# Encoder block on eight cores: memory, orders, loads and queues between the projections and the first channel mixer

## What was changed

It does six things. The Toeplitz copies take four values of t for 256 channels at once, out of a pair of PSUM banks. The convolution starts with the last quarter of the channels, its results go to two buffers in place of four, and `s_y` has a layout in which a store writes long runs; a load by token then consists of up to three DMAs of 512 B pieces. Ring loads and the WO load are issued during the convolution. Tiles 0 and 1 have their attention in the convolution, tile 2 in prep, tiles 3 to 5 in the step stage, which has 51 steps and wider spaced chains; qkv loads before the first window go on ScalarE's queue. Units 8 to 24, the first window's weights, are cast by GpSimd's queue from f32 straight into the ring and then stored to DRAM as bf16 for the later windows. In the windows the last down blocks are ordered by token tile and the result of the second half is taken out in two parts.

```diff
+    def tz_copy(i):
+        t0 = 4 * (i // 2)
+        n = min(4, WS - t0)
+        c = slice(256 * (i % 2), 256 * (i % 2) + 256)
+        return Tc[:, c, t0:t0 + n], pairs[i % 4][:, 0:256 * n].rearrange("p (t c) -> p c t", c=256)
-        def toeplitz(t):
-            wdve.wait_ge(tz, t + 1)
-            i = dve.tensor_copy(Tc[:, :, t], bank[t % 8][:])
+        def toeplitz(i):
+            wdve.wait_ge(tz, i + 1)
+            dst, src = tz_copy(i)
+            dve.tensor_copy(dst, src).then_inc(tz_dve, 1)
...
-    s_y = dram_tmp("s_y", [NW * WS, 512], F32)
+    s_y = dram_tmp("s_y", [4, WS, NW, P], F32)
-    ya = [view(o, F32, NW, P) for o in (B0, 0, 24.5, 49)]
+    ya = [view(o, F32, NW, P) for o in (B0, 73.5625)]
+    CQ = [3, 0, 1, 2]
...
-        return [(n, s_ - s0) for n, s0 in enumerate((-8, 4, 17, 28)) if s_ >= s0]
+        return [(n, s_ - s0) for n, s0 in enumerate((1, 23)) if s_ >= s0]
...
-        y_store(0)
-        qkv_load(3)
-        y_store(1)
-        for i in range(3):
-            wsp.wait_ge(d_yst[1], 16)
-            ring_load(i)
-        qkv_load(4)
-        y_store(2)
-        wsp.wait_ge(d_yst[2], 16)
-        ring_load(3)
+        for s_ in range(44):
+            if s_ in (11, 22, 33):
+                y_store(s_ // 11 - 1)
+            if s_ == 22:
+                for i in range(3):
+                    ring_load(i)
+            if s_ == 33:
+                ring_load(3)
...
         def y_load(g, t):
...
-            sp.dma_start(out=yt[t % 2], in_=s_y[n * P:(n + 1) * P, :]).then_inc(d_y[t % 2], 16)
+            for i, b, t0, m in y_parts(n):
+                dst = yt[t % 2][i:i + m, :].rearrange("p (q c) -> p q c", q=4)
+                sp.dma_start(out=dst, in_=s_y[:, t0:t0 + m, b, :].rearrange("q t c -> t q c")).then_inc(d_y[t % 2], 16)
...
+        def ring_cast(i):
+            _, src, n = unit(i)
+            wpool.wait_ge(*unit_done(i - 4))
+            if i >= 12:
+                wpool.wait_ge(*kept(i - 4))
+            pool.dma_start(out=ring[i % 4][:, 0:n], in_=src).then_inc(d_rc[i % 4], 16)
...
+        def keep(i):
+            dst, _, n = unit(i)
+            wsp.wait_ge(*ring_loaded(i))
+            sp.dma_start(out=dst, in_=ring[i % 4][:, 0:n]).then_inc(d_wb[i % 4], 16)
...
+                if w == 0 and hb % 4 == 1 and 5 <= hb <= 53:
+                    ring_cast(8 + (hb - 5) // 4 + 4)
...
+                s0 = 4 * (b - NFC) if b < 27 else 24 + 4 * (b - 28)
+                for t in (2 * h, 2 * h + 1):
+                    for j in range(4):
+                        down(w, s0 + j, t)
```

More of the change, by code:

```diff
@@ L126, in build_program @@
     arena = sb("arena", [P, ARENA_EL], BF16)
-    bank = [nc.alloc_psum_tensor("bank%d" % i, [P, 512], F32) for i in range(8)]
+    pairs = [nc.alloc_psum_tensor("pair%d" % i, [P, 1024], F32) for i in range(4)]
+    bank = [pairs[i // 2][:, (i % 2) * 512:(i % 2 + 1) * 512] for i in range(8)]
     def view(kb, dt, *shape):
@@ L214, in build_program @@
     d_qst = [sem("d_qst%d" % k) for k in range(2)]
-    d_cast = [sem("d_cast%d" % k) for k in range(6)]
+    d_cast = [sem("d_cast%d" % k) for k in range(4)]
     d_vw = [sem("d_vw%d" % k) for k in range(4)]
@@ L218, in build_program @@
     d_ring = [sem("d_ring%d" % k) for k in range(4)]
+    d_wb = [sem("d_wb%d" % k) for k in range(4)]
+    d_rc = [sem("d_rc%d" % k) for k in range(4)]
     d_wo = sem("d_wo")
@@ L260, in tr_of, with tz_sem, ring_loaded, kept @@
         return sum(len(blocks(i)) for i in range(n))
-    def pair_sem(j):
-        return (tz_dve, j // 2 + 1) if j % 2 == 0 else (tz_act, j // 2 + 1)
+    NTZ = 50
+    def tz_sem(i):
+        return (tz_dve, i // 2 + 1) if i % 2 == 0 else (tz_act, i // 2 + 1)
+    def tz_copy(i):
[3 more added lines that the diff above has]
+        return Tc[:, c, t0:t0 + n], pairs[i % 4][:, 0:256 * n].rearrange("p (t c) -> p c t", c=256)
     def unit(i):
         if i < 8:
-            return s_mem[i], 4096, i
+            return s_mem[i], wmem_d[i], 4096
         j = (i - 8) % 17
         if j < 11:
-            return s_gu[j], 4096, 10 + j
+            return s_gu[j], gu_d[j], 4096
         u, m = divmod(j - 11, 3)
-        c0, c1 = WDC[m]
-        return s_wd[u][:, c0 * 512:c1 * 512], (c1 - c0) * 512, 10 + j
+        c = slice(WDC[m][0] * 512, WDC[m][1] * 512)
+        return s_wd[u][:, c], wd_d[u][:, c], c.stop - c.start
+    def ring_loaded(i):
+        if 8 <= i < 25:
+            return d_rc[i % 4], 16 * ((i - 8) // 4 + 1)
+        if i < 8:
+            return d_ring[i % 4], 16 * (i // 4 + 1)
+        return d_ring[i % 4], 16 * (2 + len(range(25 + (i - 25) % 4, i + 1, 4)))
+    def kept(i):
+        return d_wb[i % 4], 16 * ((i - 8) // 4 + 1)
+    def y_parts(n):
+        out, i = [], 0
+        while i < P:
+            b, t = divmod(P * n + i, WS)
+            m = min(WS - t, P - i)
+            out.append((i, b, t, m))
+            i += m
+        return out
+    def y_loaded(n):
+        return 16 * sum(len(y_parts(i)) for i in range(n % 2, n + 1, 2))
     def unit_done(i):
@@ L309, in win_att @@
     def win_att(w, hb):
-        return [(n + 1, k) for n, k in win_tiles(w, hb) if n + 1 < NB]
+        return [(n + 1, k) for n, k in win_tiles(w, hb) if 5 < n + 1 < NB]
     def win_norm(w, hb):
@@ L320, in pe_program @@
     def pe_program():
-        def toeplitz(t):
-            if t >= 8:
-                wpe.wait_ge(*pair_sem(t // 2 - 4))
+        def toeplitz(i):
+            if i >= 4:
+                wpe.wait_ge(*tz_sem(i - 4))
             wpe.wait_ge(c_wh, 1)
             wpe.wait_ge(d_band, 16)
-            pe.matmul(bank[t % 8][:], band[0:31, 97 - t:97 - t + P], wh[0:31, :], start=True, stop=True).then_inc(tz, 1)
+            t0 = 4 * (i // 2)
+            n = min(4, WS - t0)
+            for t in range(n):
+                o = pe.matmul(pairs[i % 4][:, 256 * t:256 * t + 256], band[0:31, 97 - t0 - t:97 - t0 - t + P],
+                              wh[0:31, 256 * (i % 2):256 * (i % 2) + 256], start=True, stop=True)
+            o.then_inc(tz, 1)
         def a_trans(n):
@@ L364, in a_qk_trans @@
             pe.transpose(pst[:, 512:640], krot[n % 2], ident[:]).then_inc(a_qk, 1)
[L366 to L369, removed]
+        for i in range(NTZ):
+            toeplitz(i)
+        wpe.wait_ge(*tz_sem(NTZ - 2))
+        wpe.wait_ge(*tz_sem(NTZ - 1))
         a_trans(0)
@@ L626, in pe_program @@
             for n, k in conv_att(s_):
[L627 to L643, removed]
+                att(n, k, AC)
+        for i in range(48):
+            if i < 16:
+                p_kv(i)
+            elif i < 32:
+                p_wk((i - 16) // 8, i % 8)
+            else:
+                p_vw((i - 32) // 8, i % 8)
+            if i in (32, 34):
+                l_trans(0, (i - 32) // 2)
+            for n, k in prep_att(i):
+                att(n, k, AP)
+        for s_ in range(NSTEP):
+            for n, k in step_first(s_):
+                chain(n, k, KS)
+                if k == KS["ftr"]:
                     f_trans(n)
+            for n, k in step_next(s_):
+                chain(n, k, KW)
             for n, k in step_att(s_):
-                att(n, k)
+                att(n, k, AW)
             if s_ in (22, 26):
@@ L668, in act_program, with toeplitz @@
     def act_program():
-        count = {"hTm": 0}
+        count = {"hTm": 0, "steps": True}
+        steps_written = [(d_yst[3], 16)]
         xn_read = [None]
         hTm_written = [(a_xn, 0)]
[L673 to L677, removed]
+        def toeplitz(i):
+            wact.wait_ge(tz, i + 1)
+            dst, src = tz_copy(i)
+            act.copy(dst, src).then_inc(tz_act, 1)
         def a_square(n):
@@ L722, in pt_copy, with qkv_load, att @@
             act.copy(PTt[s_], b16(at["pt", n, i], 8)).then_inc(s_cp, 1)
[L724 to L729, removed]
+        def qkv_load(b):
+            wact.wait_ge(s_pv, b - 1)
+            wact.wait_ge(d_qst[b % 2], 16 * (b // 2 + 1))
+            act.dma_start(out=qkv[:, b % 3, :], in_=s_qkv[b]).then_inc(d_qkv[b % 3], 16)
+        def att(n, k, A):
+            if k in A["ex"]:
+                exps(n, A["ex"].index(k))
+            if k == A["dx"]:
                 d_exp(n)
-            if k == 10:
+            if k == A["pc"]:
                 for i in range(len(blocks(n))):
@@ L735, in square @@
         def square(n, st, done):
+            if count["steps"]:
+                wact.wait_ge(*steps_written[0])
+                act.activation(junk_steps, xr[n % NXR], AF.Square, accum_out=st[n % 2][:, 0:1]).then_inc(done, 1)
+                steps_written[0] = (done, n + 1)
+                return
             wact.wait_ge(m_sc, 2 * count["hTm"])
@@ L813, in th @@
             act.activation(thf[c % 2], bank[2 * (c % 2)][:], AF.Tanh, scale=0.5).then_inc(f_th, 1)
-        for j in range(WS // 4):
-            toeplitz(4 * j + 2)
-            toeplitz(4 * j + 3)
+        for j in range(NTZ // 2):
+            toeplitz(2 * j + 1)
```

(91 more changed lines are left out.)

308 lines of the change are left out of this document (160 added, 148 removed).

## The program it belongs to

```python
h = rms_norm(x, g_mix); u = h @ w_in + b_in
u_glu, q, k, v = split(u)                                  # 1024 | 512 | 128 | 128 columns
y_conv = silu(layer_norm(depthwise_conv31(a * sigmoid(gate)) + b_dw))   # 512 channels
y_attn = windowed_gqa(rope(q), rope(k), v, sink)           # |i-j| <= 128, blocks of 128
x += concat(y_conv, y_attn) @ w_out + b_out
x += cross_attention(rms_norm(x), rms_norm(mem))           # 256 memory rows, 4 heads
x += (silu(h2 @ w_gate) * (h2 @ w_up)) @ w_down            # h2 = rms_norm(x), 2816 wide
out = rms_norm(x, g_final)
```

## The kernel as it stood

| | us |
|---|---|
| median of three runs (lowest, highest) | 2158.14 (2155.81, 2159.05) |
| the profiled execution: time, span | 2160.68, 2159.6 |
| first projection matmul, last one | 135.7, 383.4 |
| PE busy in 20 to 155 us | 62.70 of 135, granted clock 1.00 |
| PE busy in 400 to 550 us | 81.71 of 150, granted clock 0.60 |
| PE busy in 600 to 720 us | 77.96 of 120, granted clock 0.79 and 0.80 |
| PE busy in 780 to 850 us, DMA share | 62.63 of 70, 0.92 |
| PE busy in 1000 to 2160 us, granted clock | 1124.54 of 1160, 1.00 |
| issue to landing, median: cast DRAM to DRAM of 1 MB of gate and up weights | 15.8 |
| last of the eight w_in loads: issued at, longest time to landing | 6.4, 35.2 |

### Profiler output for the unedited kernel

The page is one execution under the profiler, slowest core; times in us unless marked ns, Lnnn a source line. Parts: engine busy times, 40 slices in busy tenths (PEclk is TensorE's granted clock), DMA queues, the critical chain, the costliest instruction groups (busy, mean ns, idle before and its releaser), DMA issues.

```text
span 2159.6 us, 32553 instructions; the slowest of 8 cores (2143.7 to 2159.6 us)
## 1 busy us (share of the span) xinstructions
PE 1876.7 (87%) x10830; PEld 956.2 (44%) x10830; DVE 1180.8 (55%) x2438; ACT 917.9 (43%) x1725; POOL 113.2 (5%) x206
## 2 busy tenths in 40 slices
PE   3369999646466789999999999999999999999997
PEld 0035555435233344545444454544444454444443
DVE  9966656534443456465555646555564755554432
ACT  8964544212234234344443534444353444433210
POOL 1000000000000000000000000000000000000000
PEclk9999999557778899999999999999999999999999
DMA  7026764578910497252244225324422522432442
GB/s 138 20 67 174 197 177 123 147 160 185 266 42 25 82 173 165 90 196 100 92 141 161 98 98 197 102 83 151 151 98 98 200 103 85 140 122 95 172 162 99
DMA packets 81091, 279.31 MB, mean 129 GB/s; under 512 B 7327, under 2 KB 41761, under 8 KB 63040
## 3 DMA queue, kind: packets, MB, share of 16 engines
q1 hardware_dynamic: 77216, 245.57, 34.8%
q0 software_dynamic: 3712, 31.66, 10.0%
HBM read 271.55 MB, written 65.10 MB: 156 GB/s over the span
## 4 chain that ended last, share of the span: by engine, by line
PE 78%; DMA 7%; ACT 6%; DVE 5%; issue 4%; POOL 1%; DVEq 0%; SPq 0%; ACTq 0%; POOLq 0%
PE bank L607 13%; PE bank L580 13%; PE bank L591 13%; PE bank L341 9%; PE bank L472 5%; PE bank L486 5%; ACT arena L675 4%; DMA s_y<-arena 3%; DMA arena<-s_qkv 3%; PE bank L450 3%; PE bank L452 3%; PE bank L458 2%; PE bank L413 2%; PE bank L424 2%; DVE small L954 2%
## 5 line engine op out<-in xcount | busy, mean ns | idle before, releaser
L580 PE MATMUL bank<-arena 128*128 128x512 bf16 x1408 | 334.3, 380 | 13.0 <-DVE arena L1000 11.4
L591 PE MATMUL bank<-arena 128*128 128x512 bf16 x1408 | 333.4, 380 | 0.0
L607 PE MATMUL bank<-arena 128*128 128x512 bf16 x1408 | 323.7, 379 | 8.8 <-DVE arena L1090 8.6
L954 DVE TENSOR_REDUCE small<-bank 128x1 f32<-128x384 f32 (+1 forms) x256 | 128.7, 544 | 232.7 <-PE bank L401 232.6
L710 ACT ACTIVATE arena<-bank,small 128x384 bf16<-128x384 f32 (+1 forms) x256 | 144.4, 569 | 255.8 <-DVE small L958 255.7
L738 ACT ACTIVATE arena<-arena 128x1024 bf16<-128x1024 f32 x96 | 101.9, 1061 | 346.6 <-DVE arena L1000 316.2
L1000 DVE TENSOR_TENSOR arena<-bank,arena 128x512 f32<-128x512 f32 x192 | 127.1, 687 | 182.1 <-PE bank L452 96.8
L813 ACT ACTIVATE arena<-bank 128x512 f32<-128x512 f32 x176 | 105.3, 598 | 274.9 <-PE bank L580 234.3
L341 PE MATMUL bank<-arena 128*128 128x512 bf16 (+1 forms) x1024 | 215.3, 355 | 0.0
L580 PEld LDWEIGHTS bank<-arena 128*128 128x128 bf16 x1408 | 135.5, 98 | 170.0 <-issue 17.7
L607 PEld LDWEIGHTS bank<-arena 128*128 128x128 bf16 x1408 | 134.0, 98 | 160.7 <-issue 13.7
(11 more groups left out here) (114 smaller groups left out, 2265.0 us busy)
## 6 DMA issues: line engine op xcount, KB each, us to landing
arena<-s_gu SPq DMA_DIRECT2D x88, 1024.0 KB, 5.2
arena<-x SPq DMA_DIRECT2D x64, 512.0 KB, 6.9
arena<-s_wd SPq DMA_DIRECT2D x32, 1024.0 KB, 4.9
out<-arena SPq DMA_DIRECT2D x32, 512.0 KB, 3.5
arena<-s_wd SPq DMA_DIRECT2D x16, 768.0 KB, 4.4
s_gu<-w_gate_up POOLq DMA_DIRECT2D x11, 1024.0 KB, 15.8
s_y<-arena SPq DMA_DIRECT2D x4, 2058.0 KB
s_mem<-w_memory POOLq DMA_DIRECT2D x8, 1024.0 KB, 11.4
```

Source lines behind the costliest of these rows:

```text
L580: i = pe.matmul(bank[2 * (c % 2)][:], w4[:, 0, k, (c % 2) * P:(c % 2 + 1) * P], hTf[:, k, :], start=(k == 0), stop=(k == KC - 1))
L591: i = pe.matmul(bank[2 * (c % 2) + 1][:], w4[:, 1, k, (c % 2) * P:(c % 2 + 1) * P], hTf[:, k, :], start=(k == 0), stop=(k == KC - 1))
L607: i = pe.matmul(bank[t][:], actT[:, c, t * P:(t + 1) * P], w3[:, c - c0, :], start=(c == 0), stop=(c == NFC - 1))
L954: i = dve.tensor_reduce(a[:, 0, hh:hh + 1], at["sc", n, pp, h2][:, 0:w1], AX.X, ALU.max)
```

## On the chip

Run time went down by 8.3%.

| | before | after |
|---|---|---|
| median, us (4 runs each) | 2156.97 | 1978.64 |
| ratio, 95% interval | | 0.9169 [0.9153, 0.9185] |
| span of the profiled execution | 2159.6 | 1975.3 |

The kernel became 178.3 us faster. The time lies inside the range of the forecast; the forecast value, 2012 us, was 33 us too high.

The account below looks back on a forecast made before the run. TensorE was taken as nearly always busy from 1000 us on, so the gain must come from the first 900 us. Terms -65, -70, +5, -25, +12, +3 sum to -140 us: 2018, leaned to 2012 us, range 1970 to 2068.

Parts of the forecast that it names:

- The copies: Toeplitz stage: runs of four bring 1024 values to 1.3 to 2.5 us, so the projections start about 65 us earlier.
- The convolution and prep: Convolution and prep: long store runs, loads ahead and qkv loads off SyncE's queue remove most of 88.7 us; counted 70 us.
- The step stage: Step stage: takes over the attention of tile 3 and six more steps, but better spaced; plus 5 us.
- The first window: First window: a 24.7 us wait behind a queued qkv load goes (-25); casts, stores and load buffers add 12 us of waits.
- The later windows: Later windows: the token loads in small pieces cost perhaps 3 us more.
- The lean beyond the sum: Whole kernel: stalls also lower the clock, so the forecast goes slightly beyond the sum, 2012 us in place of 2018.
- The forecast's rival: Whole kernel: no gain from runs of four, prep clock-bound, casts and late loads hold; about 2175 us; chance of slower 0.04.

## Afterwards

### Why the prediction was right, and where it was not

**Direction and size.** Forecast 2012 us (1970 to 2068), measured 1978.64; a gain of 146 us was forecast, and 178.3 came. The direction and the largest term were right for the reason given. That the total came so near is in part luck: the second term met its size with another cause, and two small ones had the wrong sign. The main cause of the gain is the Toeplitz copies, written in runs of adjacent values: 79.8 us of the 184.3 us between the two traces. With the order of writing alone put back to single values 98 elements apart, in otherwise the kernel after, a copy of 1024 values went from 1225 to 5188 ns on VectorE and the kernel became 79.4 us slower; with that part alone put into the kernel before, it was 77.7 us faster (ratio 0.9640).

**The copies (forecast -65 us, measured -79.8).** Right in its mechanism. It argued from a row: 504 values read with a stride and written in runs of 12 took 680 ns, while 512 values written singly took 2771 ns. That row was an addition with 4-byte output, so it made the case likely and did not show it for 2-byte values; the runs did. The term was sized from 1.3 to 2.5 us a copy, and it took 1.23, the pace of another VectorE operation of 1024 values out of PSUM (1222 ns); there is no cost per run left even with runs of two. The stage then ended with TensorE's own matmuls, 8.9 to 51.3 us. The Trainium skill has a rule near this (Vector Engine (DVE) Microarchitecture Reference, 5.2 Measured stream behaviour on trn2): a stream of 4-byte words runs at full rate only in runs of at least two adjacent words that start on an 8-byte boundary, and a destination stepping 24 words each time costs 2.50 to 2.51 ns a column. The direction agrees, but for these 2-byte values the numbers differ: 5.07 ns each when single (5188 / 1024), and 1.20 ns (1226 / 1024) already in runs of two, which are a single word of 4 bytes.

**The convolution and prep (forecast -70 us, measured -53.2 and -15.2, together -68.4).** The size was met, but not by the cause that was told, so here the number was luck. The forecast took 88.7 us of chain rows behind s_y stores and loads and said that long runs in the store, loads issued ahead and qkv loads on their own queue remove most of them. But the rows are lengths of transfers; what TensorE itself waited for there was mostly something else. In the two stages its waits fell by 53.4 us, from 92.0 to 38.6: for qkv loads from 40.6 to 9.5, for ring loads from 16.0 to nothing, for VectorE in prep from 25.3 to 13.3, with 6.4 for a load of `s_v` new. Its busy time fell by 14.1 us, as the attention of tile 3 had moved to the step stage. Of the causes that were named, the qkv loads moved alone in the kernel before gave a ratio of 0.9983, 4 us: the convolution became 9.3 us shorter, prep 4.5 longer. The layout with its long runs is worth about 7 us: put back alone in the kernel after, the two stages took 7.2 us more in the mean of the eight cores, though the timed runs, with 2 us and an interval of some 6 us either way, do not resolve it. What is left are the parts that were not taken apart: ring and output weight loads issued while the convolution runs, out of a memory plan that frees their place early; two tiles of attention in the convolution in place of four; and fewer cast weights moving there (GpSimd's queue took 20.8% of the DMA engines' time in 384 to 600 us before, 16.3% of a shorter stretch, 305 to 450 us, after). Which of them carries it stays open.

**The step stage (forecast +5 us, measured -14.5).** This step failed. It counted the added attention tile and the six added steps as work and gave the spacing no price. TensorE was busy for only 87.28 us of 140.8 before, so the stage was a chain of latencies: its transposes waited 29.0 us for ScalarE's normed tile. With the chains further apart other work stands between a chain's links, and that wait fell to 8.2 us (all of TensorE's waits in the stage: from 54.0 to 39.7). Nor did the added tile cost busy time: 493 matmuls took 87.31 us where 433 had taken 87.28, at a granted clock of 0.84 in place of 0.79. That the spacing did it is read from the two traces and not tried by itself; the added attention tile, which also fills gaps, may have a share in it.

**The first window (forecast -25 + 12 us, measured -8.1).** Both terms were mis-sized. The 24.7 us were the length of a DMA row in the chain of waits, from issue to landing; TensorE itself waited 7.4 us for that load (7.1 to 12.0 on the eight cores), and hardly more can be won by removing it. And the casts into a ring of four did not make it wait at all: from the start of the window to its first down block TensorE waited 3.2 us in all, none of it for DMA, at a DMA share of 0.75, and behind that it had no wait for DMA either. The waits fell by 6.1 us in all; the other 2.0 are busy time, at a granted clock of 1.00 in place of 0.96.

**The later windows (forecast +3 us, measured -14.4 from the first down block on).** This was missed. The forecast said that the change hardly touches this stretch because TensorE is nearly always busy there. But 20.0 us of waits for VectorE stood in it, 11.4 before the first gate blocks and 8.6 before the first down blocks, and the new order of the last down blocks by token tile, with half of their results taken out earlier, removed them, at the price of 6.5 us more of waits for ScalarE's normed tile. With that order put back alone, the waits returned (11.1 and 8.6 us), the stretch took 1288.2 us as before, and the kernel 12 to 20 us more than after (1996.72 us). The loads by token in small pieces cost nothing that shows there.

**The lean beyond the sum.** The forecast went 6 us below its sum because stalls also lower the clock. The traces bear that out in part: TensorE's granted clock rose from 0.70 to 0.81 in prep, from 0.79 to 0.84 in the step stage and from 0.96 to 1.00 in the first window. In the convolution, with far fewer waits, it was lower than before, 0.52 in place of 0.56.

**The forecast's rival**, the strongest way to a slower kernel (copies in fours as slow per value as before, prep bound by a low clock, casts that hold TensorE in the first window, late loads in small pieces), would have given about 2175 us. Its first part is refuted by 1225 ns a copy, the second by prep's clock, which rose, the others by TensorE having no wait for DMA from the first window on.

### What to carry to other kernels

When a copy runs far slower than another of the same size, look at how its output is written: turn it so that at least two adjacent 2-byte values go out in a row. Price a chain row that is a DMA by how long the engine behind it really idled, and, before a queue or layout is changed to remove a wait, ask which transfer ends next on the same path. In a stretch where an engine is 98% busy, add up the few waits by name all the same; 20.0 us at the turns between blocks stood in it, and a small reordering removed them and, with 6.5 us of new waits elsewhere, won 14.4.

### What was not expected of the hardware

- Single 2-byte values written 196 bytes apart cost 5.07 ns each on VectorE (5188 ns for 1024) and 5.12 ns on ScalarE (5245 ns); in runs of two, 1.20 and 1.05 ns (1226 and 1075). The two engines are slowed alike.
- In the convolution stage after, TensorE was busy for 53.94 of 60.2 us by the profile, and yet the granted clock was 0.52, about the 1.2 GHz level. Before it, the clock was 0.81 in the 9.6 us between the projections and the convolution, in which TensorE was busy for 1.23 us; its matmuls of 42 columns had a median of 252 ns, the same as before at 0.56. From the view by windows of the kernel after, for the stretch between the two stages:

```profile
305.70:315.30 9.60, 1.23 (x17) 0.91 (x16) 3.46 (x10) 1.00 (x3) 0.00 (x0) 0.81 0.57 185
```

- With stores of one quarter of s_y in pieces of 512 B, the stretch of the path behind a store was 12.46 us, with runs of 21,504 B (42 x 128 x 4) 11.13: hardly a difference for the next user of the buffer. The price showed elsewhere. For nearly the same work, 29.37 and 30.17 MB in 145 us, the core moved 23,297 packets in place of 8,296; its DMA engines were busy for 1.00 of prep in place of 0.80, and a ring load landed late enough to hold TensorE for 9.4 us.
